# The recurrent mixer's decay-level scores, packed two positions to a product and placed between projection tiles

### What is the reference?

```python
q, f, i, og = jnp.split(x @ w_in, 4, axis=-1)
q = jax.nn.silu(q)
log_f = jnp.logaddexp(jnp.log(lb), jnp.log1p(-lb) + jax.nn.log_sigmoid(f))
k = (1.0 - lb) * jax.nn.sigmoid(-f)
b = jnp.cumsum(log_f)                      # over positions, for each channel
score[t, s] = sum_c q[t, c] * k[s, c] * exp(b[t, c] - b[s, c])   # for s <= t
o[t] = sum_s score[t, s] * i[s]
```

### What does the change do?

The data of the two groups of heads are laid out as 4 heads by 128 positions for each half of the sequence. At each level ScalarE now copies operands into one packed tile (`prepare`): the left operand has k of the first 128 positions in the first halves of the blocks and q of the last 128 positions in the second halves; the right operand is the other way round. One product per head then holds the scores of the first 128 positions above its diagonal and those of the last 128, transposed, below it. The masks have both triangles and are loaded once; one masked copy per level and group replaces two. After the last level a transposition on TensorE and one masked copy (`turn`, `finish`) bring the scores of the last 128 positions out. A group has 8 products for the diagonal, 7 times 4 for the levels, 4 across the halves and 4 transpositions.

The order changes too: q and forget tiles of heads 0 to 3 are projected first. The levels of that group stand one by one between the q and forget tiles of heads 4 to 7, and those of the second group between the chunks of the values, whose weights are now laid out in two halves of heads. The last levels, the product across and the transposition of the second group stand between the gate tiles. In the second of the two mixers the forget gate's lower bound is applied by VectorE per group, ahead of `decay`.

```diff
+    def decay(self, forget_at):
+        up, made = self.k("q_decayed").up, self.k("q_decayed").made
+        @self.k.block.vector
+        def _(dve):
+            dve.wait_ge(*forget_at)
+            dve.tensor_tensor(self.q, self.plain, self.f, ALU.mult).then_inc(*up())
+        self.q_at = made()
...
+    def prepare(self, lv):
+        k, s = self.k, 1 << lv
+        r = self.rotation
+        r["z"] += 1
+        self.zn = r["z"] % 2
+        z = k.xn[:, :, :].rearrange("p m t -> p (m t)")[:, self.zn * CH:(self.zn + 1) * CH]
+        free = r["z_read"][self.zn]
+        halves = lambda t: t.rearrange("p (n two s) -> p n two s", two=2, s=s)
+        w = 4 * P
+        @k.block.scalar
+        def _(act):
+            act.wait_ge(*self.q_at)
+            if self.k_at:
+                act.wait_ge(*self.k_at)
+            if free:
+                act.wait_ge(*free)
+            act.activation(halves(z)[:, :, 0, :], halves(self.kk)[:, :, 0, :], ACT.Copy)
+            for tile in range(2):
+                ins = act.activation(halves(z[:, tile * w:(tile + 1) * w])[:, :, 1, :],
+                                     halves(self.q[:, (1 - tile) * w:(2 - tile) * w])[:, :, 1, :], ACT.Copy)
+            ins.then_inc(*k("operands_ready").up())
+        self.operands[lv] = z, self.zn, k("operands_ready").made()
...
+    def update(self, lv):
+        k, s = self.k, 1 << lv
+        taken = self.operands[lv][2]
+        t2 = self.totals[lv].rearrange("p (n two) -> p n two", two=2)
+        N = CH // (2 * s)
+        blocks = lambda t: t.rearrange("p (n two s) -> p n two s", two=2, s=s)
+        first = t2[:, :, 0].unsqueeze(2).to_broadcast([P, N, s])
+        second = t2[:, :, 1].unsqueeze(2).to_broadcast([P, N, s])
+        q_before, k_before = self.q_at, self.k_at
+        @k.block.gpsimd
+        def _(pool):
+            pool.wait_ge(*taken)
+            pool.wait_ge(*q_before)
+            if k_before:
+                pool.wait_ge(*k_before)
+            pool.tensor_tensor(blocks(self.kk)[:, :, 0, :], blocks(self.kk)[:, :, 0, :], second, ALU.mult)\
+                .then_inc(*k("k_decayed").up())
+        @k.block.vector
+        def _(dve):
+            dve.wait_ge(*taken)
+            dve.wait_ge(*q_before)
+            ins = dve.tensor_tensor(blocks(self.q)[:, :, 1, :], blocks(self.q)[:, :, 1, :], first, ALU.mult)
+            if lv < LEVELS - 1:
+                ins = dve.tensor_tensor(self.totals[lv + 1], t2[:, :, 0], t2[:, :, 1], ALU.mult)
+            ins.then_inc(*k("q_decayed").up())
+        self.q_at, self.k_at = k("q_decayed").made(), k("k_decayed").made()
...
+    def diagonal(self, *waits):
+        for tile in range(2):
+            self.score(("diagonal", tile), lambda h: self.head(self.kk, tile, h), lambda h: self.head(self.plain, tile, h),
+                       *waits)
+        self.k_at = self.product[("diagonal", 1)][2]
...
+    def level(self, lv):
+        z, zn, at = self.operands[lv]
+        self.score(lv, lambda h: self.head(z, 0, h), lambda h: self.head(z, 1, h), at)
+        self.rotation["z_read"][zn] = self.product[lv][2]
+    def merge(self, lv):
+        k, cp = self.k, self.k("level_copied")
+        _, ps, at = self.product[lv]
+        mask = con(k, "levels", lv * P, (lv + 1) * P).bitcast(I32).unsqueeze(1).to_broadcast([P, 4, P])
+        @k.block.vector
+        def _(dve):
+            if lv == 0:
+                dve.wait_ge(*k("masks_loaded").made())
+            dve.wait_ge(*at)
+            dve.wait_ge(*self.copied)
+            dve.copy_predicated(self.at0[:, self.heads, 0:P], mask, self.square(ps)).then_inc(*cp.up())
+        self.copied = cp.made()
+        self.read(lv, self.copied)
...
+    def turn(self):
+        k = self.k
+        n, ps, free = self.bank()
+        @k.block.tensor
+        def _(pe):
+            pe.wait_ge(*self.copied)
+            pe.wait_ge(*free)
+            for h in range(4):
+                mm = pe.transpose(ps[:, h * P:(h + 1) * P], self.at0[:, self.heads.start + h, 0:P], k.ident)
+            mm.then_inc(*k("level_scores").up())
+        self.product["turned"] = n, ps, k("level_scores").made()
...
+    def finish(self):
+        k, cp = self.k, self.k("level_copied")
+        _, ps, at = self.product["turned"]
+        above = con(k, "causal", 0, P).bitcast(I32).unsqueeze(1).to_broadcast([P, 4, P])
+        upper = con(k, "upper").unsqueeze(1).to_broadcast([P, 4, P])
+        mine = self.at0[:, self.heads, 0:P]
+        @k.block.vector
+        def _(dve):
+            dve.wait_ge(*at)
+            dve.wait_ge(*self.copied)
+            dve.copy_predicated(self.at1[:, self.heads, :], above, self.square(ps))
+            dve.tensor_tensor(mine, mine, upper, ALU.mult).then_inc(*cp.up())
+        self.copied = cp.made()
+        self.read("turned", self.copied)
...
+    project(k, [query(h) for h in range(4)] + [forget(h) for h in range(4)], first=True, with_rstd=True)
...
+    def value_rows(c):
+        half, j0 = c // 4, c % 4 * 2
+        bank = lambda tt: k.ps_gu[tt][:, :] if half else k.ps_acc[:, 2 + tt, :]
+        c0 = k.used
+        @block.scalar
+        def _(act):
+            k.hi_for(act, c0)
+        @block.tensor
+        def _(pe):
+            k.wait_chunk(pe, c0)
+            if half and c % 4 == 0:
+                k.gu_free(pe, 0)
+                k.gu_free(pe, 1)
+            for i in range(2):
+                for tt in range(TT):
+                    cols = slice(tt * P, (tt + 1) * P)
+                    mm = k.rows(pe, bank(tt), c0 % NS, i * 4 * P, 4 * P, k.xn_hi[:, j0 + i, cols], k.xn_lo[:, j0 + i, cols],
+                                j0 + i == 0, j0 + i == KD - 1)
+            mm.then_inc(k.chunk_done.sem, 1)
+        @block.vector
+        def _(dve):
+            k.lo_for(dve, c0)
+            if c % 4 == 3:
+                dve.wait_ge(*k.chunk_done.at(c0 + 1))
+                dve.wait_ge(*L[half].q_at)
+                for tt in range(TT):
+                    ins = dve.tensor_scalar(rows[:, half, tt, :], bank(tt), k.rcol[:, tt:tt + 1], None, ALU.mult)
+                ins.then_inc(*up("product_read_dve"))
+        k.used += 1
+        if c % 4 == 3:
+            if half:
+                for n in range(2):
+                    k.gu_taken(n, made("product_read_dve"))
+            return made("product_read_dve")
+    forget_at = bounded(0)
+    q_ready = made("product_read_act")
+    L[0].decay(forget_at)
+    L[0].prepare(0)
+    project(k, [query(4)])
+    @block.tensor
+    def _(pe):
+        k.acc_free(pe)
+    L[0].diagonal(forget_at, q_ready)
+    for i in range(1, 8):
+        if i == 1:
+            L[0].merge_diagonal()
+        else:
+            L[0].merge(i - 2)
+        L[0].update(i - 1)
+        if i < LEVELS:
+            L[0].prepare(i)
+        project(k, [query(4 + i) if i < 4 else forget(i)])
+        L[0].level(i - 1)
+    L[0].merge(6)
+    forget_at = bounded(1)
+    q_ready = made("product_read_act")
+    L[1].decay(forget_at)
+    L[1].prepare(0)
+    value_rows(0)
+    L[1].diagonal(forget_at, q_ready)
+    for i in range(1, 8):
+        if i == 1:
+            L[1].merge_diagonal()
+        else:
+            L[1].merge(i - 2)
+        if i == 2:
+            L[0].copy_across()
+        if i == 3:
+            L[0].finish()
+        L[1].update(i - 1)
+        if i < LEVELS:
+            L[1].prepare(i)
+        rows_at = value_rows(i)
+        if i == 3:
+            first_rows_at = rows_at
+        L[1].level(i - 1)
+        if i == 1:
+            L[0].across()
+        if i == 2:
+            L[0].turn()
+    sides = [(k.ps_acc[:, 2 + n, :], [first_rows_at]) for n in range(2)]
+    L[1].merge(6)
+    acc = project(k, [gate_of(0)], banks=sides[0:1])
+    L[1].across()
+    L[1].copy_across()
+    acc += project(k, [gate_of(1)], banks=sides[1:2])
+    L[1].turn()
+    L[1].finish()
+    project(k, [gate_of(h) for h in range(2, 4)])
...
-    for lv in range(-1, LEVELS + 1):
-        s = 0 if lv < 0 else 1 << lv
-        for g in range(2):
-            h0 = HG * g
-            bank = lambda tt: k.ps_acc[:, 2 * g + tt, :]
...
-                for h in range(HG):
-                    for tt in range(2 if lv < LEVELS else 1):
-                        a = (h0 + h) * S + tt * P
-                        b = a if lv < LEVELS else a + P
-                        mm = pe.matmul(bank(tt)[:, h * P:(h + 1) * P], kk[:, a:a + P], q[:, b:b + P],
-                                       start=(h == 0), stop=True, skip_group_check=True)
...
```

More of the change, by code:

```diff
@@ L769, in _ @@
         k.load(sp, 2)
-        sp.dma_start(k.const[:, :], io["const"]).then_inc(*k("constants_loaded").up_dma())
+        sp.dma_start(k.const[:, :], io["const"][:, 0:N_CONST_1]).then_inc(*k("constants_loaded").up_dma())
         sp.dma_start(k.t5[0:32, :], io["t5"]).then_inc(*k("t5_table_loaded").up_dma())
@@ L889, in constants, with masks @@
 def constants():
-    return np.ascontiguousarray(np.concatenate(_parts, 1))
```

(177 more changed lines are left out.)

### What does the profiler show before the change?

One profiled execution on the slowest core, in us unless ns is written; L12 is line 12 of the kernel. 1 busy time (PEld: TensorE's weight loads), 2 busy tenths in 40 slices (PEclk: granted clock), 3 DMA queues, 4 the chain that ended last, 5 costly groups with the idle time before them and its releaser, 6 DMA issues.

```text
span 2721.7 us, 52063 instructions
## 1 busy us (share of the span) xinstructions
PE 2577.1 (95%) x20676; PEld 2531.2 (93%) x20676; DVE 1747.3 (64%) x2439; ACT 1289.3 (47%) x1920; POOL 100.9 (4%) x113
## 2 busy tenths in 40 slices
PE   7989989999899999998999999976999999989998
PEld 7989989999899999998899999966999999989998
DVE  7758757566675676555666676655666755776556
ACT  5735645445254454443544454445444544516444
POOL 1010010000200000000000000000000000020000
PEclk9999999999999999998999999988999999999999
DMA  6304305555155545544355455531554555424553
GB/s 246 124 24 163 124 25 207 184 172 192 41 169 182 183 148 193 182 143 140 123 187 182 162 181 185 171 109 54 186 183 167 175 183 182 170 76 146 187 185 109
DMA packets 115090, 418.35 MB, mean 154 GB/s; under 512 B 12800, under 2 KB 13952, under 8 KB 114688
## 3 DMA queue, kind: packets, MB, share of 16 engines
q1 hardware_dynamic: 114240, 413.10, 44.1%
q0 software_dynamic: 560, 2.10, 0.2%
q10 hardware_dynamic: 144, 1.05, 0.1%
HBM read 414.10 MB, written 2.10 MB: 153 GB/s over the span
## 4 chain that ended last, share of the span: by engine, by line
PE 80%; DVE 13%; ACT 4%; issue 2%; DMA 0%; POOL 0%; SPq 0%; DVEq 0%; ACTq 0%
PE ps_gu L138 16%; PE ps_gu L144 15%; PE ps_gu L139 15%; PE ps_acc L138 7%; PE ps_acc L144 7%; PE ps_acc L139 7%; DVE w_lo L98 3%; PE ps_acc L2491 1%; PE ps_acc L153 1%; ACT w_hi L90 1%; PE ps_acc L158 1%; PE ps_acc L154 1%; PE ps_gu L2129 1%; DVE arena L2507 1%; ACT xn_hi L203 1%
## 5 line engine op out<-in xcount | busy, mean ns | idle before, releaser
L98 DVE TENSOR_TENSOR w_lo<-w_raw,w_hi 128x1024 fp32r<-128x1024 f32 x781 | 951.1, 1223 | 481.9 <-ACT w_hi L90 481.1
L138 PE MATMUL ps_gu<-xn_hi,w_hi 128*128 128x256 f32 x3856 | 1097.3, 287 | 40.7 <-DVE w_lo L98 25.1
L139 PE MATMUL ps_gu<-xn_hi,w_lo 128*128 128x256 f32 x3856 | 1090.2, 285 | 0.0
L144 PE MATMUL ps_gu<-xn_lo,w_hi 128*128 128x256 f32 x3856 | 1045.0, 284 | 0.0
L90 ACT ACTIVATE w_hi<-w_raw 128x1024 fp32r<-128x1024 f32 x781 | 819.9, 1055 | 440.9 <-PE ps_gu L144 306.4
L138 PEld LDWEIGHTS ps_gu<-xn_hi,w_hi 128*128 128x128 f32 x3856 | 747.9, 194 | 47.2 <-DVE w_lo L98 31.5
L139 PEld LDWEIGHTS ps_gu<-xn_hi,w_lo 128*128 128x128 f32 x3856 | 748.6, 194 | 0.2
L144 PEld LDWEIGHTS ps_gu<-xn_lo,w_hi 128*128 128x128 f32 x3856 | 719.7, 192 | 0.0
L138 PE MATMUL ps_acc<-h_hi,w_hi 128*128 128x256 f32 x1496 | 420.3, 281 | 1.3 <-DVE h_lo L524 1.3
L144 PE MATMUL ps_acc<-h_lo,w_hi 128*128 128x256 f32 x1496 | 420.3, 281 | 0.0
L139 PE MATMUL ps_acc<-h_hi,w_lo 128*128 128x256 f32 x1496 | 416.5, 278 | 0.0
(11 more groups left out here) (409 smaller groups left out, 2800.3 us busy)
## 6 DMA issues: line engine op xcount, KB each, us to landing
w_raw<-in_w_dram SPq DMA_DIRECT2D x781, 512.0 KB, 3.9
const<-in_const_dram SPq DMA_DIRECT2D x1, 1280.0 KB, 12.6
x_res<-in_x_dram SPq DMA_DIRECT2D x2, 512.0 KB, 8.0
distance_rows<-arena POOLq DMA_DIRECT2D x1, 1024.0 KB, 5.9
p_all<-distance_rows POOLq DMA_DIRECT2D x2, 512.0 KB, 6.2
p_all<-in_p_dram ACTq DMA_DIRECT2D x1, 1024.0 KB, 5.8
out_dram<-x_res SPq DMA_DIRECT2D x8, 128.0 KB, 1.9
vec<-in_vec_dram SPq DMA_DIRECT2D x1, 170.0 KB, 3.4
```

The lines of the kernel that those rows point to most:

```text
L98: dve.tensor_tensor(self.w_lo[:, s, :], self.w_raw[:, c % NR, :], self.w_hi[:, s, :], ALU.subtract)\
L138: pe.matmul(out, self.w_hi[:, s, j0:j0 + width], rhs_hi, start=start, stop=False, skip_group_check=True)
L139: pe.matmul(out, self.w_lo[:, s, j0:j0 + width], rhs_hi, start=False, stop=False, skip_group_check=True)
L144: return pe.matmul(out, self.w_hi[:, s, j0:j0 + width], rhs_lo, start=False, stop=last, skip_group_check=True)
```

### How long did it take before?

| what | value |
|---|---|
| median of 3 runs | 2721.85 us (2721.85 to 2724.53) |
| the profiled execution, its own time | 2723.68 us |
| the profiled execution, its span | 2721.7 us |
| PE busy | 2577.1 us (95%) |
| DVE busy | 1747.3 us (64%) |
| ACT busy | 1289.3 us (47%) |
| POOL busy | 100.9 us (4%) |
| chain that ended last | PE 80%, DVE 13%, ACT 4%, issue 2% |

### Faster or slower?

The edit hardly moved the run time (-0.21%).

The kernel with the change took 2716.85 us (median of 18 runs, 2713.05 to 2720.76), the kernel before 2722.68 us on the same occasions (18 runs). The ratio is 0.9979 with a 95% interval of 0.9972 to 0.9986: 5.8 us faster, 0.2%.

The account below looks back on a forecast made before the run. TensorE was taken to bound the kernel: at best 19 us saved per mixer, less 13 to 15 us of waits, left about 5 plus 2 to 4 us, about 8 in all. Forecast 2713 us, range 2693 to 2734.

Parts of the forecast that it names:

- The sign: Whole kernel: faster by over 0.2%, chance 0.57; within 0.2%, 0.22; slower by over 0.2%, 0.21.
- the reason why most of the gain is lost: In the levels: their work sits in the in-order queues of VectorE and ScalarE beside the splitting of weights, so TensorE waits.
- the stage that was costed: The levels in each mixer, last projection product to first value product: 41.8 us before, at best 19 us less.
- Interleaving: Levels between projected tiles and chunks: TensorE's waits of 13 to 15 us per mixer lose most of the gain.
- The step: Merge, multiplications, packing, high part, low part and scaling follow one another on VectorE and ScalarE: 4.8 to 5.3 us.
- The terms that I gave: Per step: merge 0.7, q 0.7, totals 0.2 to 0.6, packing 1.1, high part 1.0, low part 1.2, scaling 0.35 us.
- What TensorE has to do: Levels: 136 products become 88, saving at best 19 us per mixer; a step needs 2.9 us plus 1.0 for the level.
- The waits: TensorE waits 1 to 1.4 us in most of 14 steps, longer at group starts: 13 to 15 us per mixer.
- Gain by mixer: About 5 us in the first mixer, plus 2 to 4 in the second.
- My own terms for the second: Second mixer: eight lower-bound operations before each group, about 2.8 us each group, nearly eat the gain of 5 us.
- The other side: Levels: strided packing and two more ScalarE table loads make a step 6 us; 14 us more waiting per mixer, about 2740 us.

### Why was the prediction right, and which terms were off?

The main cause of the small gain is shown: ScalarE's queue held the packing of the level's operands ahead of the split of the next weights (their high part), VectorE had to wait for this high part before it could write the low part and then scale the last product, and so the two engines worked one after the other while TensorE waited. Between 637 and 730 us, in the first mixer, VectorE stood idle 32.8 us for high parts. With ScalarE's split moved ahead of the packing, and nothing else, these waits were 0.8 us and the kernel took 2677.72 us instead of 2716.85 us. With the order of the change and one more copy of 0.52 us in each of the 28 packings it took 2729.64 us, 12.8 us more than the change. With both it took 2679.03 us, only 1.3 us more than with the split moved alone.

The Trainium skill's page "PSUM — Partial Sum Buffer", section "Engine vs sequencer instructions", says that the queues of ScalarE and VectorE are strictly first in, first out. The trace agrees: ScalarE stood idle for 1.15 us, waiting for VectorE's totals, then packed from 650.74 to 651.99 us, and the high part that stood behind the packing in the queue began only at 651.89. That its inputs were there is seen with the split placed ahead: 19 of the 20 high parts of this stage then began without a wait, and one waited 2.6 us for TensorE.

- **The number.** The forecast was 2713 us, a gain of 9 us; measured 2716.85, a gain of 5.8 us. The sign is right and so is the reason why most of the gain is lost. That the size came out so near is in part luck: in place of 5 us in the first mixer and 2 to 4 us in the second, the stage that was costed gained 2.4 us and lost 2.7, and 5.0 us came from a clock that the forecast left out (below).
- **Interleaving.** I expected it to lose most of what packing brings. A kernel with the packing and no interleaving took 2710.0 us, 6.9 us less than the change, so in this order of the queues it lost more than it brought. With the split moved ahead of the packing the interleaving is worth 32.3 us (2677.72 against 2710.0 us).
- **The step.** A step is one tile or chunk with one level behind it. I had 4.8 to 5.3 us for VectorE's and ScalarE's work of a step one after the other. The terms that I gave add up to 4.9 to 5.3 us without the scaling of the product and to 5.25 to 5.65 us with it, so for projected tiles the sum was too low. Measured from one scaling on VectorE to the next, the six steps of the first group that have a packing took 5.5 us on average (642.17 to 674.97 us; 6.6 for the first, then 5.1 to 5.5), and the last, without a packing, 3.2 us. In the second group the masked copies were 5.4 us apart (690.77 to 717.84, 5 steps), 4.8 to 5.1 each but for one of 7.5, in which the first group's transposition and values are read as well. The mechanism held, and 4.8 to 5.3 us was somewhat too small.
- **What TensorE has to do.** I said that 48 products of 0.26 us go and with them the 7 us of waits of before, 19 us a mixer at best. This was too small. With the split moved ahead TensorE is busy all the time, and the stage is 93.3 us where before it was 115.6: 22.3 us less in the first mixer, 20.3 in the second. A level among the projection products costs 0.8 us, not 1.0: in that kernel its 8 instructions start at 661.89 us and the next tile at 662.70. By an estimate from this, 14 levels make 2.8 us a mixer.
- **The waits.** I had 13 to 15 us a mixer, as 1 to 1.4 us in most of 14 steps and more at the start of each group; 14 such steps alone are 14 to 20 us, so this sum too was low by its own terms. Against the kernel with the split moved ahead, where a step takes 3.8 us (levels at 658.12, 661.89 and 665.65 us), a step of 5.5 us loses 1.7 us, and the change's stage is longer by 19.9 and 23.0 us. That is the term that was off most; the error in the work of TensorE, 3.3 and 1.3 us on the other side, hid a part of it. The windows show less idle time than that in the first mixer, 15.2 us, because TensorE was also longer busy with the same instructions: 77.67 us against 73.90. In part of the stage its granted clock was 0.86 (700 to 712 us).
- **Gain by mixer.** I had 5 us in the first and 2 to 4 in the second. The stage gained 2.4 us in the first and lost 2.7 in the second. My own terms for the second did not give 2 to 4: twice 2.8 us for the lower bound is more than the gain of 5 before it. The second has the lower bound on VectorE ahead of the product of q with its decay: eight operations from 2342.31 to 2344.7 us for the first group and again from 2387.16 us for the second, 2.4 us each, close to the 2.8 that I had, and ahead of the second group's diagonal TensorE waited 4.0 us at once.
- **What I left out.** The value products behind the levels themselves became shorter, by the clock. Before, TensorE had waited 2.4 and 0.8 us and had been busy 4.63 of the 8 us ahead of them, and the first value products ran at a granted clock of 0.50, the lower of the two levels, 1.2 GHz. After, gate tiles stand in front of them without gaps and the clock is 1.00. The groups of the first mixer, before:

```profile
L2556 PE MATMUL ps_acc<-arena 128*128 128x256 f32 x16 | 7.2, 547 | 0.8 <-DVE arena L2509 0.8
```

and after:

```profile
L2817 PE MATMUL ps_acc<-arena 128*128 128x256 f32 x16 | 4.8, 380 | 0.0
```

All value products took 8.3 us before (733.83 to 742.16) and 5.2 us after (729.71 to 734.95, each until the start of the last row plus 0.23 us). The second mixer saved about 1.9 us in the same way (7.1 against 5.2 us). Together 5.0 us, so most of the measured gain is this clock, and the stages nearly cancel (2.4 less, 2.7 more). This sum rests on one profiled execution of each kernel, whose spans differ by 4.2 us; 1.7 us of them lie ahead of the first mixer, where the change does hardly anything, so parts of 1 to 2 us are not told from the spread between executions.

- **The other side.** The case that I gave for a slower kernel, 6 us a step by strided packing and ScalarE's loads of function tables, didn't come: the packing took 1.25 us and table loads of 1.28 us fell into idle time of ScalarE, except in part at the change from silu to sigmoid.

### What carries over to other kernels?

When work is slid between steps of a pipeline that two engines feed, write down each engine's queue over one step and look for a pair that waits for each other in turn. Put what the other engine needs next (here the split of weights, whose inputs lie ready) ahead of what has slack, and check with one added instruction in either order whether a piece is on the path. Idle time of an engine at 50% busy is no proof of slack. Look also at what runs behind the stage that you change: here the value products ran at a granted clock of 0.50 behind a stretch with waits and at 1.00 behind tiles without gaps.

### What did the runs show of the hardware?

VectorE's operations with two inputs in SBUF did not end before a multiplication of GpSimd that was running when they began. A kernel with the packing, but with the levels of both groups in one block between the projected tiles and the values, took 2710.0 us. In its first mixer a product of 16 elements in each partition took 1.02 us beside GpSimd and 0.16 us alone. One of 512 took 1.10 us beside it (from 683.34 us, while GpSimd worked until 683.90) and 0.67 us alone. The masked copy, which reads its data from PSUM, took 0.73 us beside it (686.61 us) and 0.71 us alone. In the change the same befell the split at 639.86 us, 2.38 instead of 1.22 us. Summed over the levels of that mixer this is some 8 us, an estimate from its rows (about 1.3 us for each of 6 to 7 levels), enough to explain why its block of levels lasted 33.6 us where I had expected 29. VectorE was busy 32.48 us of this block, so longer operations of VectorE make the block longer. TensorE's granted clock was 0.85 in the block as well, and no run took GpSimd's work away, so the share of each is argued from the trace only. The Trainium skill's "GPSIMD Engine Reference", section "Specifications", says that GpSimd shares its SBUF interfaces with VectorE and contends with instructions that have two SBUF inputs. The trace agrees, with 1.02 us against 0.16 us, and VectorE's operation ended only after GpSimd's.
